# Hybrid SSD and attention block: modulation product in float32 from the raw weight chunks, conditioning vector in four column groups of TensorE

**Profiler page.** One profiled execution on the slowest core, in us unless ns is written; L12 is line 12 of the kernel. 1 busy time (PEld: TensorE's weight loads), 2 busy tenths in 40 slices (PEclk: granted clock), 3 DMA queues, 4 the chain that ended last, 5 costly groups with the idle time before them and its releaser, 6 DMA issues. The chain is left out here.

```text
span 2691.1 us, 27845 instructions
## 1 busy us (share of the span) xinstructions
PE 2370.1 (88%) x10239; PEld 1865.6 (69%) x10239; DVE 1339.0 (50%) x1346; ACT 1057.4 (39%) x956; POOL 71.5 (3%) x111
## 2 busy tenths in 40 slices
PE   3689999979887877888778889999799999999999
PEld 2467888877655655666666667778688888877777
DVE  4752222123565555777676755554544444444333
ACT  4532222123355444444444434333444444443332
POOL 0000000000100001000000000000000000000000
PEclk9999999969989898999999989999899999999999
DMA  7933333216745555454444455645455555554553
GB/s 266 311 117 125 110 125 109 102 63 208 212 150 193 168 179 165 156 169 154 154 154 159 151 215 188 206 144 196 148 181 187 187 179 182 184 182 174 183 185 135
DMA packets 225435, 454.32 MB, mean 169 GB/s; under 512 B 11732, under 2 KB 14532, under 8 KB 224104
## 3 DMA queue, kind: packets, MB, share of 16 engines
q1 hardware_dynamic: 202704, 399.01, 43.2%
q0 software_dynamic: 8240, 32.12, 3.8%
q10 hardware_dynamic: 14440, 22.50, 2.3%
HBM read 429.47 MB, written 24.13 MB: 169 GB/s over the span
## 5 line engine op out<-in xcount | busy, mean ns | idle before, releaser
L1188 DVE TENSOR_TENSOR w_lo<-raw,w_hi 128x2048 fp32r<-128x2048 f32 x381 | 871.8, 2289 | 1008.6 <-ACT w_hi L889 1008.3
L539 PE MATMUL PS<-w_hi,act_hi 128*128 128x512 f32 (+1 forms) x2592 | 1051.7, 406 | 93.4 <-DVE w_lo L1188 60.6
L889 ACT ACTIVATE w_hi<-raw 128x2048 fp32r<-128x2048 f32 x381 | 726.9, 1910 | 902.0 <-PE PS L541 855.3
L540 PE MATMUL PS<-w_lo,act_hi 128*128 128x512 f32 (+1 forms) x2592 | 1037.5, 400 | 0.0
L541 PE MATMUL PS<-w_hi,act_lo 128*128 128x512 f32 (+1 forms) x2592 | 1035.8, 400 | 0.0
L539 PEld LDWEIGHTS PS<-w_hi,act_hi 128*128 128x128 f32 x2592 | 503.6, 194 | 239.8 <-issue 89.6
L541 PEld LDWEIGHTS PS<-w_hi,act_lo 128*128 128x128 f32 x2592 | 503.0, 194 | 119.1
L540 PEld LDWEIGHTS PS<-w_lo,act_hi 128*128 128x128 f32 x2592 | 503.7, 194 | 115.5 <-issue 1.7
L569 PE MATMUL PS<-w_hi,c 128*128 128x512 f32 x384 | 175.6, 457 | 117.3 <-DVE w_lo L1188 112.6
L569 PEld LDWEIGHTS PS<-w_hi,c 128*128 128x128 f32 x384 | 79.8, 208 | 163.5 <-issue 142.1
L570 PE MATMUL PS<-w_lo,c 128*128 128x512 f32 x384 | 165.2, 430 | 0.0
(11 more groups left out here) (204 smaller groups left out, 1175.6 us busy)
## 6 DMA issues: line engine op xcount, KB each, us to landing
raw<-in_w_in SPq DMA_DIRECT2D x104, 1024.0 KB, 5.0
raw<-in_w_mod SPq DMA_DIRECT2D x96, 1024.0 KB, 5.1
raw<-in_w_ffn_in SPq DMA_DIRECT2D x88, 1024.0 KB, 4.9
raw<-in_w_ffn_out SPq DMA_DIRECT2D x44, 1024.0 KB, 5.1
raw<-in_w_attn_br SPq DMA_DIRECT2D x16, 1024.0 KB, 5.0
raw<-in_w_ssm_br SPq DMA_DIRECT2D x16, 1024.0 KB, 5.1
raw<-in_w_o SPq DMA_DIRECT2D x16, 1024.0 KB, 5.0
proj_lat<-stage ACTq DMA_DIRECT2D x52, 256.0 KB, 2.2
```

The costliest lines, as they stand in the source:

```text
L539: nc.tensor.matmul(dst, x_hi, hi_w[:, k, :], start=begin, stop=False)
L540: nc.tensor.matmul(dst, x_hi, lo_w[:, k, :], start=False, stop=False)
L889: nc.scalar.activation(dst, src, ACT.Copy).then_inc(hi_ready, 1)
L1188: nc.vector.tensor_tensor(o, r, h, ALU.subtract).then_inc(lo_ready, 1)
```

**Timings so far.**

- median of 3 runs: 2692.27 us
- profiled execution, first to last instruction: 2691.1 us
- PE busy: 2370.1 us, 88%
- DVE busy: 1339.0 us, 50%
- ACT busy: 1057.4 us, 39%
- DMA, mean over the span: 169 GB/s
- split of weights on DVE (L1188), 381 times: 871.8 us
- split of weights on ACT (L889), 381 times: 726.9 us
- modulation matmuls (L569, L570), 768: 340.8 us

**Reference program.**

```python
m = jax.nn.silu(c) @ w_mod + b_mod             # c (1, 2048), w_mod (2048, 12288): 6 rows of 2048 for the latents
mc = jax.nn.silu(c_ctx) @ w_mod + b_mod        # the same product for the context vector
sh1, sc1, gt1, sh2, sc2, gt2 = split(m, 6)
p_l = modulate(rms(x) * norm1, sh1, sc1) @ w_in          # w_in (2048, 13376)
p_c = modulate(rms(ctx) * norm1, csh1, csc1) @ w_in      # needed columns only
# z, x/B/C, dt | q, k, v | gates
ssm_br = (bidirectional chunked SSD, gated by silu(z), grouped rms) @ w_ssm_br
attn_br = (16 query heads on 4 key heads, rotary, keys of latents and context) @ w_attn_br
x_mid = x + gt1 * (merge(gates, ssm_br, attn_br) @ w_o)
out = x_mid + gt2 * swiglu(modulate(rms(x_mid) * norm2, sh2, sc2), w_ffn_in, w_ffn_out)
```

**Modification.** The conditioning operand becomes `cc`, [128, 16, 32] in float32: both vectors, repeated 16 times over 32 columns, with no hi and lo form. A modulation chunk is no longer split: ACT and DVE skip it (`ph.split[p]` is false), and PE multiplies straight from `raw`, in float32. Of the four 128-row pieces of a chunk, piece j goes to column group j of the array (columns 32j to 32j+31, `tile_position=(0, 32 * j)`) and to PSUM partitions 32j to 32j+31: 4 matmuls a chunk instead of 8. The four partial sums are added in `mod_turn`: instead of four transposes of 128 columns, four matmuls with the 2-column matrix `pick`, which sums the groups and turns the block at once. DVE's sum of hi and lo goes (L1213), the bias step reads PSUM itself. A raw buffer of a modulation chunk is free when PE has used it, no longer when DVE has read it, so SP waits for `pe_used` there. Split buffers are dealt out over the split chunks alone (`slot`). One wait is added on DVE ahead of the second norm, for the stores of the second gate (`g2_out`).

```diff
@@ -46,12 +46,19 @@
 RAW, SPL = 4, 2
+ORDER = {"z": ["z0", "m0", "m1", "z1", "m2", "m3", "z2", "m4", "m5", "z3", "m6", "m7"],
+         "g": ["g0", "m0", "g1", "m1", "g2", "m2", "g3", "m3"]}
+
+
 class Phase:
-    def __init__(self, name, n, chunks, kind, tiles, banks, staged=False):
-        self.name, self.n, self.chunks, self.kind = name, n, chunks, kind
+    def __init__(self, name, n, chunks, tiles, banks, staged=False):
+        self.name, self.n, self.chunks = name, n, chunks
         self.tiles, self.banks, self.staged = tiles, banks, staged
+        what = ORDER[name] if name in ORDER else [("m" if name == "mod" else "w")] * chunks
+        self.split = [w[0] != "m" for w in what]
+        self.slot = [sum(self.split[:p]) % SPL for p in range(chunks)]
 def plan(phases):
...
@@ -74,23 +81,27 @@
             if ph.staged:
                 for b in range(len(ph.banks)):
                     staged[b] += 16
-            row = [[], [], [], []]
+            row = [[], [], [], [], []]
             for p in range(ph.chunks):
                 s = p % RAW
                 loads[s] += 1
                 row[0].append(loads[s] * 16)
                 row[1].append(raw_user[s])
-                row[2].append(count[ph.kind])
-                raw_user[s] = (ph.kind, count[ph.kind])
-                if ph.kind == "split":
-                    row[3].append(spl_user[p % SPL])
-                    spl_user[p % SPL] = count["split"]
+                row[3].append(used)
+                if ph.split[p]:
+                    raw_user[s] = ("lo", split)
+                    row[2].append(split)
+                    row[4].append(spl_user[ph.slot[p]])
+                    spl_user[ph.slot[p]] = used
+                    split += 1
                 else:
-                    row[3].append(None)
-                count[ph.kind] += 1
-            for a, b in zip((ph.loaded, ph.raw_prev, ph.index, ph.spl_prev), row):
+                    raw_user[s] = ("pe", used)
+                    row[2].append(None)
+                    row[4].append(None)
+                used += 1
+            for a, b in zip((ph.loaded, ph.raw_prev, ph.index, ph.used, ph.spl_prev), row):
                 a.append(b)
-        ph.banks_end, ph.staged_end, ph.count_end = banks, list(staged), dict(count)
+        ph.banks_end, ph.staged_end = banks, list(staged)


 def lin(values, i):
...
@@ -204,7 +213,7 @@
         s_A = ExitStack()
         act1_hi = sb("act1_hi", [P, 32, T], F32R, s_A)
         act1_lo = sb("act1_lo", [P, 32, T], F32R, s_A)
-        c4 = sb("c4", [P, KT, P], F32R, s_A)
+        cc = sb("cc", [P, KT, 32], F32, s_A)
         res4 = sb("res4", [P, NB], F32, s_A)
         s_0 = ExitStack()
         x_tok = sb("x_tok", [P, 4, D], F32, s_0)
@@ -318,7 +327,7 @@
         def wait_bank(eng, ph, i, b):

             if b % len(ph.tiles) == len(ph.tiles) - 1:
-                eng.wait_ge(pe_used, lin(col(ph.index, last_chunk(ph, b)), i) + 1)
+                eng.wait_ge(pe_used, lin(col(ph.used, last_chunk(ph, b)), i) + 1)
             else:
                 before = b // len(ph.tiles) * (len(ph.tiles) - 1) + b % len(ph.tiles)
                 eng.wait_ge(bank_done, lin(ph.done0, i) + before + 1)
@@ -414,7 +423,10 @@
                 user = prev[i if isinstance(i, int) else 1]
                 if user is not None:
                     idx = user[1] if isinstance(i, int) else lin([u[1] if u else None for u in prev], i)
-                    sp.wait_ge(lo_ready, idx + 1)
+                    if user[0] == "lo":
+                        sp.wait_ge(lo_ready, idx + 1)
+                    else:
+                        sp.wait_ge(pe_used, idx + 1)
                 if ph is p_dt:
                     dst = raw[:, s, :, :].rearrange("p k n -> p (k n)")[:, 0:KT * 64].rearrange(
                         "p (k n) -> p k n", n=64)
@@ -518,7 +530,7 @@

                 pe.wait_ge(hi_ready, lin(col(ph.index, p), i) + 1)
                 pe.wait_ge(lo_ready, lin(col(ph.index, p), i) + 1)
-                s = p % SPL
+                s = ph.slot[p]
                 n, ks = (64, KT) if ph is p_dt else (NB, CK_T)
                 hi_w = w_hi[:, s, :, :].rearrange("p k n -> p (k n)")[:, 0:ks * n].rearrange("p (k n) -> p k n", n=n)
                 lo_w = w_lo[:, s, :, :].rearrange("p k n -> p (k n)")[:, 0:ks * n].rearrange("p (k n) -> p k n", n=n)
@@ -560,25 +572,23 @@

             def mod_chunk(ph, i, p, b, q):

-                pe.wait_ge(hi_ready, lin(col(ph.index, p), i) + 1)
-                pe.wait_ge(lo_ready, lin(col(ph.index, p), i) + 1)
+                pe.wait_ge(raw_loaded[p % RAW], lin(col(ph.loaded, p), i))
                 if q == 0 and not (isinstance(b, int) and b == 0):
-                    pe.wait_ge(m_red, b * 1)
-                for k in range(CK_T):
-                    cond = c4[:, q * CK_T + k, :]
-                    nc.tensor.matmul(PS[:, 7, :], cond, w_hi[:, p % SPL, k, :], start=(q == 0 and k == 0), stop=False)
-                    last = nc.tensor.matmul(PS[:, 7, :], cond, w_lo[:, p % SPL, k, :], start=False,
-                                            stop=(q == 3 and k == CK_T - 1))
+                    pe.wait_ge(mod_ready, b * 1)
+                for j in range(CK_T):
+                    last = nc.tensor.matmul(PS[32 * j:32 * j + 32, 7, :], cc[:, q * CK_T + j, :], raw[:, p % RAW, j, :],
+                                            start=(q == 0), stop=(q == 3), tile_position=(0, 32 * j))
                 last.then_inc(pe_used, 1)

             def mod_turn(b):

                 pe.wait_ge(m_copied, b + 1)
                 for j in range(4):
-                    last = nc.tensor.transpose(PS[:, 7, j * P:(j + 1) * P], res4[:, j * P:(j + 1) * P], ident[:, :])
+                    last = nc.tensor.matmul(PS[:, 7, 2 * j:2 * j + 2], res4[:, j * P:(j + 1) * P], pick[:, :],
+                                            start=True, stop=True)
                 last.then_inc(m_T, 1)

-            pe.wait_ge(c_split, 2)
+            pe.wait_ge(cc_ready, 2)

             def mod_block(i):
                 for p in range(4):
@@ -881,9 +891,11 @@

             def high(ph, i, p):

+                if not ph.split[p]:
+                    return
                 act.wait_ge(raw_loaded[p % RAW], lin(col(ph.loaded, p), i))
                 wait_split_slot(act, ph, i, p)
-                dst, src = w_hi[:, p % SPL, :, :], raw[:, p % RAW, :, :]
+                dst, src = w_hi[:, ph.slot[p], :, :], raw[:, p % RAW, :, :]
                 if ph is p_dt:
                     dst, src = [v.rearrange("p k n -> p (k n)")[:, 0:KT * 64] for v in (dst, src)]
                 nc.scalar.activation(dst, src, ACT.Copy).then_inc(hi_ready, 1)
@@ -1172,17 +1184,18 @@
             nc.vector.tensor_copy(c_col[:, :], PS[:, 4, 336:368]).then_inc(cols_ready, 1)

             dve.wait_ge(cols_ready, 5)
-            cond = c_col[:, :].rearrange("p (w k) -> p k w", w=2).unsqueeze(2).to_broadcast([P, KT, P // 4, 2])
-            c4v = c4[:, :, :].rearrange("p k (r w l) -> p k r w l", w=2, l=2)
-            nc.vector.tensor_copy(c4v[:, :, :, :, 0], cond).then_inc(c_split, 1)
-            dve.wait_ge(c_split, 1)
-            nc.vector.tensor_tensor(c4v[:, :, :, :, 1], cond, c4v[:, :, :, :, 0].bitcast(F32),
-                                    ALU.subtract).then_inc(c_split, 1)
+            cond = c_col[:, :].rearrange("p (w k) -> p k w", w=2).unsqueeze(2).to_broadcast([P, KT, 16, 2])
+            nc.vector.tensor_copy(cc[:, :, :].rearrange("p k (r w) -> p k r w", w=2), cond).then_inc(cc_ready, 1)
+            nc.vector.tensor_reduce(pick[:, :], ident[:, :].rearrange("p (j r) -> p r j", j=4)[:, 0:2, :], AX_X,
+                                    ALU.add).then_inc(cc_ready, 1)

             def low(ph, i, p):

+                if not ph.split[p]:
+                    return
                 dve.wait_ge(hi_ready, lin(col(ph.index, p), i) + 1)
-                r, h, o = raw[:, p % RAW, :, :], w_hi[:, p % SPL, :, :].bitcast(F32), w_lo[:, p % SPL, :, :]
+                q = ph.slot[p]
+                r, h, o = raw[:, p % RAW, :, :], w_hi[:, q, :, :].bitcast(F32), w_lo[:, q, :, :]
                 if ph is p_dt:
                     r, h, o = [v.rearrange("p k n -> p (k n)")[:, 0:KT * 64] for v in (r, h, o)]
                 nc.vector.tensor_tensor(o, r, h, ALU.subtract).then_inc(lo_ready, 1)
@@ -1207,13 +1220,7 @@
             def mod_cols(b):

                 dve.wait_ge(m_T, b + 1)
-                if not (isinstance(b, int) and b == 0):
-                    dve.wait_ge(mod_ready, b * 1)
-                turned = PS[:, 7, :].rearrange("p (j c) -> p j c", j=4)[:, :, 0:4].rearrange("p j (w l) -> p j w l", l=2)
-                nc.vector.tensor_reduce(m2[:, :].rearrange("p (j w) -> p j w", w=2), turned, AX_X,
-                                        ALU.add).then_inc(m_red, 1)
-                dve.wait_ge(m_red, b + 1)
```

(26 more changed lines are left out.)

18 lines of the change are left out of this document (2 added, 16 removed).

**Forecast.** No single engine was taken as the bound: the modulation stage, z steps and g steps each have their own limit. 2691.1 - 26 - 18 - 24 = 2623 us for the profiled execution, 2624 for the median; range 2603 to 2690.

**Outcome.** The edit saved 2.9% of the run time.

The changed kernel takes 2612.52 us, the median of 4 runs (2611.05 to 2613.42), against 2691.96 us of the kernel before, the median of 4 runs beside them (2691.59 to 2692.89): a ratio of 0.9705, 95% interval 0.9693 to 0.9716. The profiled execution fell from 2691.1 to 2611.3 us, by 79.8.

A forecast was written before the change was run, and what follows sets the result against it.

The forecast's parts named there:

- modulation stage: First stage, modulation chunks only: without splits more loads are in flight and loads set the pace; -26 us.
- z: Four z steps: waits of modulation chunks go, waits ahead of z chunks stay; 79.9 to 75.3 us a step, -18 us.
- g: Eight g steps: g2's split on ACT comes earlier, so g2 starts earlier; -3.0 us a step, -24 us.
- everything else: Turn, SP's wait for PE's use of a chunk, wait for the second gate's stores: nothing beyond the counted terms.
- The chunk on PE: PE's four float32 matmuls per modulation chunk: 2.15 us forecast, against 1.93 now, between ends of 1.0 and 3.43.
- the likeliest case: Column groups overlap in pairs, five slots of 0.43, 2.15 us a modulation chunk; total 2624 us, chance 0.42.
- the rival of all groups at once: All four column groups overlap in both passes, 1.0 us a modulation chunk; total 2610 us, chance 0.20.
- no overlap: Rival: eight passes one behind the other, 3.43 us a modulation chunk; +9 - 6 - 20 = -17, total 2675, chance 0.26.
- the price of a load: Modulation stage: 2.9 us taken for each 1.05 MB load, from a range of 2.6 to 3.1.
- Waits ahead of W chunks: z steps: PE still waits 3.0, 1.7, 3.7 and 2.9 us ahead of the four z projection chunks.
- the low clock: z steps: the clock falls after gaps as it does now; 4 us added, giving 75.3 us a step.
- Slower rival: No overlap and low clock in the modulation stage, 6.9 us a chunk; +119, 2785 in all; chance 0.12.

The follow-up runs named there:

- e1: Changed kernel with all four float32 matmuls of a modulation chunk in one column group, so they cannot overlap: 2679.50 us, ratio 0.9950 to the kernel before.
- e3: Changed kernel with each modulation matmul done twice and `cc` halved, no split: 2631.35 us, ratio 0.9767 to the kernel before.
- e2: Changed kernel with 128 stationary columns (the two vectors repeated 64 times), no column groups, no split: 2687.72 us, ratio 0.9979 to the kernel before.
- e7: Changed kernel loading only half of each `w_mod` chunk in the modulation stage and multiplying that half twice: 2578.58 us, ratio 0.9588 to the kernel before.
- e4: Changed kernel with the split of modulation chunks still done on ACT and DVE, its result unused: 2702.64 us, ratio 1.0039 to the kernel before.
- e5: Changed kernel with ACT and DVE splitting z and g chunks one position earlier in their programs: 2546.52 us, ratio 0.9465 to the kernel before.
- e10: The kernel with z and g splits one position earlier, but g3's split left behind the weighting: 2524.47 us, ratio 0.9372 to the kernel before.

**Why the prediction was right and where it was wrong.**

**Total.** 2612.5 measured, 2624 forecast, inside the range of 2603 to 2690. In the profile: modulation stage -31.0 for -26, z -23.2 for -18, g -24.3 for -24, everything else -1.3 for 0.

**The chunk on PE: the step that failed.** The forecast was 2.15 us, from "only passes of different groups overlap", so that pass 2 of group j and pass 1 of group j+1 run together. Measured: 0.90 us, against 3.45 in e1 without overlap (3.43 was the upper bound). The order of the records in the trace of before said nothing of the order in which groups may run. So the likeliest case was the wrong one, and the rival of all groups at once (1.0 us a chunk, 2610) was right, with a chance of 0.20. That 2624 came so near is partly luck: a chunk's price counts little in the forecast, and where it counted the forecast made it too small. e3, at 1.75 us a chunk and so cheaper than the 2.15 assumed, already measured 2631. For the right price the forecast was the rival's 2610, 2.5 us off, and for no overlap 2675, 4.5 off. The Trainium skill ("TensorE: Matmul & The Clock Gate", Part 3, packing small matmuls) has matmuls in different column groups run at once. Here that holds for float32 with both passes, 3.45 / 0.90 = 3.8 times for four groups. The Trainium skill's "TensorEngine Tiling (Array Packing)", Key Properties, has a drain at each change of the tiling mode. The rows of e1 and e2 fit it: weight loads no longer run ahead across the change, going in costs 0.09 us and coming out 0.12. The prediction's sum left this out; over the 64 chunks of z and g it is some 13 us of PE's time (my estimate, 64 x 0.21), and how much of it reaches the total no run shows.

**Modulation stage.** The mechanism was right: more loads in flight. By landing time over pace they were 3.2 (8.6 us to land, one every 2.7), not the full four, where before they were 1.5. Its size was off in the price of a load, 2.9 us for 1.05 MB; 388 GB/s is 2.7, and 28 loads at 0.2 less are 5.6 us. e3 (twice the matmuls, same end) and e7 (half the bytes, 34.4 us earlier) show that the loads set it, and e4 (splits kept, 15.5 us later) that half of the gain hangs on the missing splits.

**z.** Waits ahead of W chunks came as foreseen, 52.0 us for 4 x 11.3 = 45, longest 4.2 for 3.7. The shorter chunk fits both differences in their direction: 7 us more of waits and 5 more of gain. The term that was mis-sized is the low clock: 4 us a step, and the W chunks alone, at 7.17 us for the 5.6 in the sum, take 6.3 us a step more. That is 9 us too little in four steps. The forecast for 1.0 us a chunk was -27, measured -23.2: only 4 between, so other terms, which no run isolates, erred the other way.

**g.** The step is 61.6 us for 61.5, PE's wait for g2 5.92 for 5. The cause, two splits fewer ahead of g2's, is shown by e4 from one side (splits kept: no gain) and by e1 from the other (82 us more on PE: same length). But the term should have moved with the chunk's price, and it did so neither in the way forecast nor evenly: -25.3 at 3.45 us, -16.1 at 1.75 (e3), -24.3 at 0.90. The traces show where the difference lies. Against the changed kernel, e3 has 27 us more of modulation chunks and 14 us less of idle time, and its W chunks stay at 6.5 us. In e1 the chunks cost 82 us more, but PE idles 55 us less and a W chunk takes 5.8 us, 22 us less in 32. So e3 pays for its longer chunks and gets no clock back (0.93, and 0.99 in e1). Why the clock came back in the one and not in the other stays open.

**Slower rival.** It fell in both parts: the groups overlap, and without overlap the clock stays at 0.95 (e1, e2). Its evidence was not of the same kind either: the 64-column products of the earlier trace rows have 64 moving columns and a stationary operand of 128, the changed kernel's have 512 moving and 32 stationary. The low clock did come into the modulation stage, 0.65, and e3 shows that it costs little or nothing there. Not for more idle time: in the same 70 us PE was busy 46.2 us before, at 0.98:

```profile
40.00:110.00 70.00, 46.22 (x180) 31.61 (x180) 51.04 (x36) 43.41 (x29) 0.00 (x0) 0.98 0.85 287
```

What the runs do show is that PE had less to do for each load: 0.90 us of matmuls in 2.7 us at 0.65, but 1.75 in 2.7 (e3) at 0.95, and 0.90 for a half load of 1.7 us (e7) at 0.97. No run isolates the cause.

**What I did not see.** In z and g the relief moved waits rather than removing them: 77.4 us of waits ahead of modulation chunks went, and 70.7 appeared ahead of W chunks. The prediction named these waits and took them as given. e5 and e10 show that they were the larger prize: -88 us more by moving splits, more than the change itself brought.

**What to carry to other kernels.**

When work is taken off a helper engine, look where its remaining steps stand in its program; a step behind foreign work makes the same wait one chunk later, and moving it can be worth more than the removal. Price a cheaper product at little where its engine waits anyway (with the splits kept, e4, it was a loss; with them gone, 54 us less of matmuls brought 15 us in z and g), and at its full size only where that engine is the limit. Where loads and engines share a buffer ring, ask what the release of a buffer does to the number of loads in flight: the changed kernel's first stage gained 31 us with 3.2 loads in flight for 1.5.
